# The first two tiles of the even mixer, made token part by token part inside the load stage

**Profiler page.** The page is one execution under the profiler, slowest core; times in us unless marked ns, Lnnn a source line. Parts: engine busy times, 40 slices in busy tenths (PEclk is TensorE's granted clock), DMA queues, the critical chain, the costliest instruction groups (busy, mean ns, idle before and its releaser), DMA issues.

```text
span 2596.7 us, 40702 instructions
## 1 busy us (share of the span) xinstructions
PE 2394.8 (92%) x15756; PEld 2296.8 (88%) x15756; DVE 1553.1 (60%) x1842; ACT 714.0 (27%) x1302; POOL 1040.9 (40%) x707
## 2 busy tenths in 40 slices
PE   6999989897998899998799999999999999799997
PEld 6989989897997788897799999999999999698887
DVE  5899999997546232225776767676766555223223
ACT  4222223222224312104422222222222123302214
POOL 4322322221223424544556565655653225153453
PEclk8999999998998899999799999999999999899999
DMA  3111211111121313313022121212123211322331
GB/s 108 47 52 56 60 53 54 57 49 58 59 92 33 106 46 122 121 54 104 17 59 67 58 66 57 66 57 65 57 64 136 96 63 37 114 86 73 121 121 73
DMA packets 228660, 187.20 MB, mean 72 GB/s; under 512 B 11146, under 2 KB 219538, under 8 KB 228546
## 3 DMA queue, kind: packets, MB, share of 16 engines
q1 hardware_dynamic: 218560, 174.94, 21.5%
q10 hardware_dynamic: 9986, 10.68, 1.2%
HBM read 161.73 MB, written 23.84 MB: 71 GB/s over the span
## 4 chain that ended last, share of the span: by engine, by line
issue 37%; PE 36%; POOL 17%; DVE 6%; ACT 2%; DMA 1%; POOLq 0%; SPq 0%; DVEq 0%; ACTq 0%
PE PS L267 20%; POOL w_lo L197 8%; PE PS L1929 6%; POOL w_lo L190 5%; PE PS L1386 2%; PE PS L1471 2%; PE PS L1432 2%; POOL norm_ACC L343 1%; POOL odd_B L1904 1%; POOL w_raw L1911 1%; PE PS L1440 1%; ACT a_E L1612 1%; PE PS L1411 1%; PE PS L2481 0%; DVE a_st L1674 0%
## 5 line engine op out<-in xcount | busy, mean ns | idle before, releaser
L190 POOL TENSOR_TENSOR w_lo<-w_raw,w_hi 128x512 fp32r<-128x512 f32 x276 | 396.3, 1442 | 829.6 <-ACT w_hi L184 822.1
L267 PE MATMUL PS<-h_hi,w_hi 128*128 128x364 f32 x1344 | 301.7, 333 | 21.9 <-POOL w_lo L190 10.4
L267 PE MATMUL PS<-h_hi,w_lo 128*128 128x364 f32 x1344 | 299.9, 332 | 0.0
L267 PE MATMUL PS<-h_lo,w_hi 128*128 128x364 f32 x1344 | 298.6, 330 | 0.0
L215 POOL TENSOR_TENSOR w_hi<-w_raw,ones 128x512 fp32r<-128x512 f32 x96 | 123.6, 1288 | 343.0 <-PE PS L267 244.8
L197 POOL TENSOR_TENSOR w_lo<-odd_B,w_hi 128x512 fp32r<-128x512 f32 x128 | 183.3, 1432 | 190.5 <-ACT w_hi L2037 190.4
L267 PE MATMUL PS<-y_hi,w_hi 128*128 128x364 f32 x960 | 218.7, 337 | 42.4 <-ACT e_GS L854 12.1
L267 PEld LDWEIGHTS PS<-h_hi,w_hi 128*128 128x128 f32 x1344 | 234.2, 190 | 25.8 <-issue 19.2
L267 PEld LDWEIGHTS PS<-h_hi,w_lo 128*128 128x128 f32 x1344 | 236.1, 190 | 0.0
L267 PEld LDWEIGHTS PS<-h_lo,w_hi 128*128 128x128 f32 x1344 | 235.1, 189 | 0.0
L267 PE MATMUL PS<-y_lo,w_hi 128*128 128x364 f32 x960 | 218.1, 336 | 0.0
(11 more groups left out here) (318 smaller groups left out, 5254.8 us busy)
## 6 DMA issues: line engine op xcount, KB each, us to landing
odd_B<-in_w_in_odd SPq DMA_DIRECT2D x96, 256.0 KB, 3.0
w_raw<-in_w_in_even SPq DMA_DIRECT2D x80, 256.0 KB, 2.9
a_KV<-in_cache_mem_k SPq DMA_DIRECT2D x64, 256.0 KB, 4.8
a_KV<-in_cache_mem_v SPq DMA_DIRECT2D x64, 256.0 KB, 4.5
y_scratch<-odd_CV SPq DMA_DIRECT2D x16, 544.0 KB, 2.7
odd_YR<-y_scratch SPq DMA_DIRECT2D x8, 1088.0 KB, 5.4
w_raw<-in_w_out_even SPq DMA_DIRECT2D x32, 256.0 KB, 2.7
w_raw<-in_w_q SPq DMA_DIRECT2D x32, 256.0 KB, 2.8
```

The costliest lines, as they stand in the source:

```text
L190: c.nc.gpsimd.tensor_tensor(c.Wl[:, slot % SPLIT, :], c.Wraw[:, slot % RAW, :], c.Wh[:, slot % SPLIT, :].bitcast(F32), ALU.subtract).then_ ...
L267: mm = pe.matmul(ps[:, q, 0:PART], w, a[:, q * PART:(q + 1) * PART], start=first and n == 0, stop=last and n == 2)
```

**Old kernel.**

| | before |
|---|---|
| time, median of 3 runs (lowest to highest) | 2593.14 us (2591.21 to 2599.09) |
| the three runs | 2593.14, 2599.09, 2591.21 us |
| span of the profiled execution (its device time is not given apart) | 2596.7 us |
| PE (TensorE matmul) busy | 2394.8 us, 92% |
| PEld (weight load) busy | 2296.8 us, 88% |
| DVE (VectorE) busy | 1553.1 us, 60% |
| ACT (ScalarE) busy | 714.0 us, 27% |
| POOL (GpSimd) busy | 1040.9 us, 40% |

**Reference program.**

```python
def rmsnorm(x, g):
    xf = x.astype(jnp.float32)
    y = xf * lax.rsqrt(jnp.mean(xf * xf, axis=-1, keepdims=True) + EPS)
    return (y * g.astype(jnp.float32)).astype(x.dtype)

def even_mixer(h, hist_pool, hist_conv, start_pos, w_in, ...):
    z = jnp.einsum('btd,de->bte', h, w_in)
    a_in, a_gate, b_val, b_glu, b_gate = jnp.split(z, [W_A, 2 * W_A, 2 * W_A + W_B, 2 * W_A + 2 * W_B], axis=-1)
    ...
```

**Patch.** Turned x now takes banks 2 and 5 (tile even, or tile 6 and later) or 1 and 4 (odd tiles up to 5); turned h has banks 6 and 7 alone, one tile deep. Weight units 0 and 1 are loaded behind x tile 3, and units 0 to 3 are rounded and split in rounds 4 and 6 of the load. Behind the turns of tiles 4 to 8 TensorE makes the matmuls of token part 0 (k 0-2, 3-5, 6-7) and part 1 (k 0-2, 3-7); part 2 follows the load. The counts of matmuls, 96 and 48, and their shapes stay.

```diff
--- before.py
+++ after.py
@@ -486,12 +486,26 @@
     gained = sem("x_gained")
     hi, lo = sem("x_hi"), sem("x_lo")
     LAG = 2
+    PARTS_READY = (2, 5, tiles - 1)
+    STEPS = {4: (0, range(0, 3)), 5: (0, range(3, 6)), 6: (0, range(6, KD)), 7: (1, range(0, 3)), 8: (1, range(3, KD))}
+    first_srcs = first_units(c.dram["w_in_even"][0], 3 * WB, 2 * WB)
 
     def rows(t):
         return P if t < T // P else NS
 
-    def turned(base, t, h):
-        return c.PS[:, base + 2 * (t % 2) + h, :].rearrange("p (k n) -> p k n", k=4)[:, :, 0:rows(t)]
+    def x_banks(t):
+
+        return (1, 4) if t % 2 and t <= PARTS_READY[1] else (2, 5)
+
+    def before_in_banks(t):
+
+        return t - 2 if t <= PARTS_READY[1] + 1 else t - 1
+
+    def x_turned_in(t, h):
+        return c.PS[:, x_banks(t)[h], :].rearrange("p (k n) -> p k n", k=4)[:, :, 0:rows(t)]
+
+    def h_turned_in(t, h):
+        return c.PS[:, 6 + h, :].rearrange("p (k n) -> p k n", k=4)[:, :, 0:rows(t)]
 
     def columns(buffer, t, h):
         return buffer[:, 4 * h:4 * h + 4, t * P:t * P + rows(t)]
@@ -499,10 +513,6 @@
     def copies(engine, t):
 
         return t // 2 + 1 if engine == "act" else 2 * (t + 1) - (t // 2 + 1)
-
-    def wait_ready(pe):
-        pe.wait_ge(lo, 2 * tiles)
-        pe.wait_ge(const_made, 5)
 
     def sync(sp):
         r = c.dram
@@ -517,6 +527,11 @@
         sp.dma_start(GR[:, :], r["norm_mix"][0].partition_broadcast(P)).then_inc(gain_in, 16)
         for t in range(1, tiles):
             load(t)
+            if t == 3:
+                G.load(sp, 0, 0, first_srcs[0], wait=False)
+                G.load(sp, 1, 1, first_srcs[1], wait=False)
+        G.load(sp, 2, 2, first_srcs[2])
+        G.load(sp, 3, 3, first_srcs[3])
 
     def gpsimd(pool):
         nc.gpsimd.memset(c.ident[:, :], 0.0).then_inc(ident_zero, 1)
@@ -530,28 +545,55 @@
             if t >= 3:
                 pool.wait_ge(h_turned, 2 * (t - 2))
             nc.gpsimd.tensor_tensor(HR[0:n, t % 3, :], XN[0:n, t, :], GR[0:n, :], ALU.mult).then_inc(gained, 1)
+            if t in (4, 6):
+                G.low(pool, t - 4, t - 4)
+                G.low(pool, t - 3, t - 3)
 
     def tensor(pe):
-        def turn(t, source, base, signal):
+        def turn_half(t, h, source, bank, signal):
             n = rows(t)
-            for h in range(2):
-                for k in range(4):
-                    mm = pe.transpose(c.PS[:, base + 2 * (t % 2) + h, k * P:k * P + n],
-                                      source[0:n, (4 * h + k) * P:(4 * h + k + 1) * P], c.ident[0:n, 0:n])
-                mm.then_inc(signal, 1)
+            for k in range(4):
+                mm = pe.transpose(c.PS[:, bank, k * P:k * P + n],
+                                  source[0:n, (4 * h + k) * P:(4 * h + k + 1) * P], c.ident[0:n, 0:n])
+            mm.then_inc(signal, 1)
+
+        def wait_copied(t):
+            for engine in ("act", "dve"):
+                pe.wait_ge(x_copied[engine], copies(engine, t))
 
         def turn_x(t):
             pe.wait_ge(x_in[t], 16)
             if t >= 2:
-                for engine in ("act", "dve"):
-                    pe.wait_ge(x_copied[engine], copies(engine, t - 2))
-            turn(t, XN[:, t, :], 0, x_turned)
+                wait_copied(before_in_banks(t))
+            for h in range(2):
+                turn_half(t, h, XN[:, t, :], x_banks(t)[h], x_turned)
 
         def turn_h(t):
             pe.wait_ge(scaled, t + 1)
-            if t >= 2:
-                pe.wait_ge(lo, 2 * (t - 1))
-            turn(t, HR[:, t % 3, :], 4, h_turned)
+            for h in range(2):
+                if t:
+                    pe.wait_ge(lo, 2 * (t - 1) + h + 1)
+                turn_half(t, h, HR[:, t % 3, :], 6 + h, h_turned)
+
+        def first_part(q, ks):
+
+            if 0 in ks:
+                pe.wait_ge(lo, 2 * (PARTS_READY[q] + 1))
+                if q:
+                    wait_copied(PARTS_READY[q])
+                if q == 2:
+                    pe.wait_ge(const_made, 5)
+            for k in ks:
+                for b in range(2):
+                    n = 2 * (k // 4) + b
+                    if q == 0 and k % 4 == 0:
+                        pe.wait_ge(G.w_split, n + 1)
+                    cols, tokens = slice(P * (k % 4), P * (k % 4 + 1)), slice(q * PART, (q + 1) * PART)
+                    for w, a, m in ((c.Wh, c.Hh, 0), (c.Wh, c.Hl, 1), (c.Wl, c.Hh, 2)):
+                        mm = pe.matmul(group(c, b)[:, q, 0:PART], w[:, n, cols], a[:, k, tokens],
+                                       start=k == 0 and m == 0, stop=k == KD - 1 and m == 2)
+                    if q == 2 and k % 4 == 3:
+                        mm.then_inc(G.half, 2)
 
         def turn_prm():
             pe.wait_ge(prm_in, 160)
@@ -566,9 +608,12 @@
             turn_x(t)
             if t:
                 turn_h(t - 1)
+            if t in STEPS:
+                first_part(*STEPS[t])
         turn_h(tiles - 1)
-        pe.wait_ge(lo, 2 * (tiles - 1))
+        pe.wait_ge(lo, 2 * tiles)
         turn_prm()
+        first_part(2, range(KD))
 
     def scalar(act):
         r = c.dram
@@ -590,17 +635,15 @@
             t = i - 1
             if t % 2 == 0 and t < tiles:
                 act.wait_ge(x_turned, 2 * t + 1)
-                nc.scalar.activation(columns(c.X, t, 0), turned(0, t, 0), ACT.Copy).then_inc(x_copied["act"], 1)
+                nc.scalar.activation(columns(c.X, t, 0), x_turned_in(t, 0), ACT.Copy).then_inc(x_copied["act"], 1)
             t = i - LAG
             if t >= 0:
                 for h in range(2):
                     act.wait_ge(h_turned, 2 * t + h + 1)
-                    nc.scalar.activation(columns(c.Hh, t, h), turned(4, t, h), ACT.Copy).then_inc(hi, 1)
-            if i == tiles - 1:
-                G.high(act, 0, 0)
-                G.high(act, 1, 1)
-        G.high(act, 2, 2)
-        G.high(act, 3, 3)
+                    nc.scalar.activation(columns(c.Hh, t, h), h_turned_in(t, h), ACT.Copy).then_inc(hi, 1)
+            if i in (4, 6):
+                G.high(act, i - 4, i - 4)
+                G.high(act, i - 3, i - 3)
 
     def vector(dve):
         v = nc.vector
@@ -620,19 +663,18 @@
                 v.tensor_scalar(HR[0:n, i % 3, :], HR[0:n, i % 3, :], ST[0:n, i:i + 1], None, ALU.mult).then_inc(scaled, 1)
                 for h in range(1 - i % 2, 2):
                     dve.wait_ge(x_turned, 2 * i + h + 1)
-                    v.tensor_copy(columns(c.X, i, h), turned(0, i, h)).then_inc(x_copied["dve"], 1)
+                    v.tensor_copy(columns(c.X, i, h), x_turned_in(i, h)).then_inc(x_copied["dve"], 1)
             t = i - LAG
             if t >= 0:
                 for h in range(2):
                     dve.wait_ge(hi, 2 * t + h + 1)
-                    v.tensor_tensor(columns(c.Hl, t, h), turned(4, t, h), columns(c.Hh, t, h).bitcast(F32),
+                    v.tensor_tensor(columns(c.Hl, t, h), h_turned_in(t, h), columns(c.Hh, t, h).bitcast(F32),
                                     ALU.subtract).then_inc(lo, 1)
         for h in range(2):
             dve.wait_ge(prm_turned, h + 1)
             v.tensor_copy(c.prm[:, 4 * h:4 * h + 4, :],
                           c.PS[:, 6 + h, 0:4 * ROWS].rearrange("p (k n) -> p k n", k=4)).then_inc(prm_copied, 1)
 
-    c.wait_first_input = wait_ready
     c.wait_parameters = lambda e: e.wait_ge(prm_copied, 2)
     return Stage(sync, gpsimd, tensor, scalar, vector)
 
@@ -740,10 +782,11 @@
             if kind in ("glu", "val", "ain", "agate", "bgate"):
                 part = {"ain": 0, "agate": 1, "val": 2, "glu": 3, "bgate": 4}[kind]
                 cols = part * WB + j * P
-                if tile == ("val", 0):
+                if j == 0 and kind in ("glu", "val"):
+                    u += 2
                     continue
-                for src in first_units(w_in, cols, 2 * WB) if u == 0 else in_units(w_in, cols):
-                    G.load(sp, u, u, src, wait=u >= RAW)
+                for src in in_units(w_in, cols):
+                    G.load(sp, u, u, src)
                     u += 1
             elif kind == "pool" and j % 2 == 0:
                 G.load(sp, u, u, r["pool_w"][0, j // 2].rearrange("(k p) n -> p k n", p=P))
@@ -767,8 +810,6 @@
                     sp.dma_start(CB[:, n % 2, :], scratch[n]).then_inc(c_in[n % 2], 16)
 
     def gpsimd(pool):
-        for u in range(SPLIT):
-            G.low(pool, u, u)
         G.low_rest(pool, 0, UNITS)
         norm.gpsimd(pool, 0, G, UNITS)
 
@@ -803,10 +844,7 @@
             kind, j, n = tile[0], tile[1], number[tile]
             before = n // 2 if n >= 2 else None
             if kind in ("glu", "val", "ain", "agate", "bgate"):
-                if n == 0:
-                    c.wait_first_input(pe)
-                    G.first_tiles(pe, lambda k: None, 0)
-                elif n > 1:
+                if n > 1:
                     G.in_tile(pe, u, u, n % 2, before)
                 u += 2
```

(1 more changed line is left out.)

**After the run.** The kernel needs nearly the same time, 0.28% more.

The changed kernel takes 2601.52 us (median of 10, 2597.12 to 2606.09), the kernel before 2594.39 us (median of 10, 2589.14 to 2599.09); ratio 1.0028, 95% interval 1.0020 to 1.0036. It is 7.1 us slower. The profiled execution spans 2604.3 us (2596.7 before).

A forecast was written before the change was run, and what follows sets the result against it. VectorE was taken to pace the load until about 46 us, then TensorE the first two mixer tiles. Removed 17.5 us, added 15.5 and 5, less about 1 of slack: 2 us longer, 2595 us, between 2586 and 2603.

The forecast's parts named there:

- 17.5 us removed behind the load: After the load: 96 matmuls (15.5 us) and most of 2 us of slow clock leave, about 17.5 us.
- 19.5 added to it: In the load: 15.5 us of moved matmuls and 5 of waits for weights, less about 1 us of slack.
- the parts lengthen the load: Load, steps 4 to 8: matmuls between turn of h and next turn of x add nearly their own 15.5 us.
- step 4: Load loop, first round with moved matmuls: they wait for weights GpSimd makes only in those rounds, 2 us, an estimate.
- step 5: Load loop, next round: matmuls wait for weights GpSimd makes only in those rounds, 3 us, an estimate.
- slack in the ring: Load, steps 4 to 8: turns, matmuls, copies and h_lo wait on each other in series; slack takes off about 1 us.
- the strongest way to the other side: In the load: early weights, VectorE's work covering half of each part, 8 to 10 us gained, 2584 us; faster by over 0.3% 0.15.

**Why the prediction was right in its range and wrong in its terms.**

The change made the kernel 7.1 us slower: 2601.52 us, ratio 1.0028 (1.0020 to 1.0036). Forecast were 2595 us, between 2586 and 2603, most likely within 0.3%. The sum forecast was 17.5 us removed behind the load and 19.5 added to it; measured were 18.05 removed, 24.1 added, and 1.0 more at the start of the third tile.

**The main cause.** The load stage grew by 24.1 us (its last `h_lo` ends at 69.94 us instead of 45.82), more than the 18.05 us of matmuls that left the place behind it, and the largest single part of the growth is not the matmuls. It is the weights' making in rounds 4 and 6: GpSimd splits two units (2.5 us) ahead of its multiply for the next tile, and VectorE, which sets the pace, waits for that multiply. With all matmuls put back behind the load, but the weights still made in those rounds, the load ended at 62.09 us; with the weights also put back, at 50.70. That is 11.4 us for the weights: 8.0 in the two rounds right behind the splits (a round runs from one tile's last `h_lo` to the next), the rest in rounds in which TensorE's turns ran at a granted clock of 0.50 to 0.64. With the matmuls left in the load and only the weights made a round or two earlier, the kernel took 2595.06 us, ratio to the kernel before 1.0002 (0.9991 to 1.0012): the loss was gone. The matmuls' place is the second cause: with the weights left where they were and only the next turn of x put ahead of each round's matmuls (a part), the kernel took 2596.78 us, ratio 1.0007 (0.9996 to 1.0017).

The account of the load, from one trace of each kernel. By the end of the load alone it is: new banks 4.9 us (45.82 to 50.70), weights 11.4 (to 62.09), matmuls 7.9 (to 69.94). Some 2 us stand in the wrong place there: when the `h_lo` of tile 2 ended, before any of the moved matmuls ran, the kernel with the banks alone was at 33.09 us, the one with late weights and no matmuls in the load at 33.01, and the changed one at 30.94, with granted clocks between 25 and 30 us of 0.50, 0.50 and 1.00. Counted from that moment to the end of the load it took 16.7 us in the kernel before, 17.6 with the new banks, 29.1 with late weights too, and 39.0 with the matmuls too. Up to that moment the changed kernel had lost 1.8 us (30.94 against 29.15). Taking that for the banks too, its 24.1 us are: banks 2.7, weights 11.5, matmuls 9.9. Less 18.05, plus 1.0, this gives 7.1 us.

**Point by point.**

- Forecast: about 17.5 us leave the place behind the load. Right: 18.05.
- Forecast: the parts lengthen the load by nearly their own 15.5 us, because they stand between the turn of h and the turn of x. The mechanism is right, but the measured size is about two thirds of the forecast: 9.9 us with late weights, 10.2 with early ones. When the next turn of x was put ahead of the part, the rounds that the part had stretched fell from 11.44 to 4.94 us and from 6.00 to 3.08, and the time fell by 4.7 us. One reason for the smaller size is the clock, which the forecast put only behind the load: without parts TensorE has long idle times in the load, the granted clock falls to 0.50 to 0.66 in several stretches, and a turn of h takes 1.94 us instead of 1.16; with the parts in the load and the weights early it was 1.00 in every stretch of 5 us from 30 us on. How the rest divides was not measured.
- Forecast: the matmuls wait for the weights 2 us in step 4 and 3 in step 5. This term failed. Those waits were 1.5 us in all, none in step 4, and the weights cost 11.5 us without the parts. With the parts in the load, making them a round or two earlier gave back 6.45 us of it. The forecast named the multiply behind the splits, but didn't follow it to VectorE. VectorE waits 2.5 to 3.0 us for it and then finds GpSimd's next multiply beside its own, which takes 2.74 to 2.76 us instead of 0.75. That alone made rounds 5 and 7 of the load 4.0 us longer each with no matmul in them. In the changed kernel it happened once, in round 5. In round 6 TensorE, idle for 3.48 us ahead of it, went on at a granted clock of 0.79 and 0.66, where it was 1.00 with the weights earlier; that round fell from 11.44 to 6.53 us with them.
- Forecast: less about 1 us of slack in the ring of turns, copies and `h_lo`, with one pair of banks for turned h. Wrong in sign: the single pair of banks for turned h cost 4.9 us of load by itself (50.70 against 45.82 us). Some 2 of these belong to the granted clock of 0.50 between 25 and 30 us, which the changed kernel did not have; there the banks cost 2.7.
- Not foreseen: the order by token parts finishes the first of the two tiles three matmuls before the second and not nine, so ScalarE starts 1.0 us later on the evacuation that stands ahead of the third tile's weights. TensorE waits 2.32 us for them instead of 1.33. All variants with the token parts have this 2.31 or 2.32.
- Forecast as the strongest way to the other side: weights early enough and half of each part covered, 8 to 10 us gained. There is such a way, but not with this order, and it gains less: with the weights made earlier and the turn of x ahead of the part the kernel took 2589.56 us, ratio 0.9979 (0.9969 to 0.9988), 5.8 us under the kernel before.

So the range held by luck: the parts cost 5.6 us less than forecast, while weights and banks, forecast at 5 less 1, cost 14.2. What is left of the two errors, with the 1.0 us of the third tile and the 0.55 us more removed, is the 5 us between the forecast 2 and the measured 7.1.

**What to carry to other kernels.**

When work is moved into a loop that another engine paces, its helpers move too: follow each of them (here a 2.5 us split on GpSimd) through its engine's order to the pacing engine, and put it where that engine's queue has a gap. Within the paced loop, issue first what the pacing engine waits for, and the filler behind it; here the turn of x ahead of the part. And if two outputs are interleaved to finish together, look at what was started from the one that used to finish first. When two such kernels are compared from one trace each, count from a moment ahead of the first difference between them: here 2 us of the load were the granted clock before any moved matmul ran.

**What the runs showed of the hardware.**

VectorE's multiply of 128x1024 float32 (SBUF to SBUF) took 0.75 us alone and 2.74 to 2.77 us where GpSimd's multiply of the same size began just before it. In the changed kernel GpSimd's two multiplies ran from 31.84 to 36.56 us, and VectorE's, begun at 34.35, ended at 37.11, 0.55 us after GpSimd's. In the kernel before, multiplies of VectorE begun at 29.26 and 36.76, 0.58 and 1.41 us after GpSimd's, took 2.35 and 1.51 us and ended 0.56 us after GpSimd's. VectorE's copies and `h_lo`, which read PSUM, kept their times beside GpSimd's work: in the kernel with only the new banks (matmuls and weights put back) `h_lo` took 1.28 us for two at 38.99 us, while a GpSimd multiply ran from 37.62 to 39.98.

The Trainium skill, page "SBUF — State Buffer", section "SBUF: two separate sides", says that VectorE and GpSimd share one pair of ports as a lock, so that for certain kinds of VectorE operation the engine that comes second waits for the whole instruction of the other. The trace agrees for this multiply: 2.76 us against 0.75, and an end just after GpSimd's however late it began.

The granted clock also rose on transposes alone: 1.00 between 35 and 40 us in that same kernel, where TensorE had 18 of them and nothing else.
